# One projection job of a hybrid attention trunk moved from between small jobs to the middle of six wide ones

### What is the reference?

```python
h = rms_norm(x, g_mix[l])
parts = jnp.split(h @ w_in[l], IN_SPLITS, axis=-1)
a_q, a_k, a_v, b_cq, b_ckv, b_kr = parts[:6]
c_parts = parts[6:6 + 3 * N_C_GROUPS]          # three groups of (q, k, v), 512 columns each
m_q, gate_pre = parts[6 + 3 * N_C_GROUPS:]
# A: banded attention; B: latent attention, q and kv each through a second small projection
q_up = (rms_norm(b_cq, b_qa_norm[l]) @ b_w_uq[l])     # 384 rows
kv_up = (rms_norm(b_ckv, b_kva_norm[l]) @ b_w_ukv[l]) # 256 rows
# C: dilated attention in three groups, dilation 1, 4, 16
for g, (win, dil) in enumerate(C_PATTERNS):
    cq, ck, cv = c_parts[3 * g:3 * g + 3]
    qc = apply_rope(rms_norm(cq...), cos_h, sin_h); kc = apply_rope(rms_norm(ck...), cos_h, sin_h)
    o_g, lse_g = dilated_group(qc, kc, cv..., win, dil)
# M: attention of m_q into the projected memory tokens (mk, mv)
y = jnp.einsum('bsnc,ncd->bsnd', o, w_branch[l])
x = x + jnp.einsum('bsnd,de->bse', sigmoid(gate_pre + b_gate) * y, w_out[l])
x = x + jnp.square(jax.nn.relu(rms_norm(x, g_mlp[l]) @ w_up[l])) @ w_down[l]
```

### What was edited?

The job for the values of C's third group (`vC2`) no longer stands between B's two query jobs and B's two key and value jobs. It now stands after three of the six jobs for C's queries and keys. Its values are staged in M's values (`vM`), which M's heads have read by then, and no longer in the place of C's first keys (`kC0`). The copy waits for M's last product with the values, and C's turned probabilities, which lie in the same place of the buffer, wait for the move. M's heads are placed ahead of these jobs in the code, over a stretch that ends one job of 512 columns earlier on the axis, and B's heads begin that much earlier and have that much longer.

```diff
         last_c = steps[-1]["pv"] if l else None
+        last_b = last_b if l else None
...
-        j = w_in(COL["c"] + 8 * BW, BW)
-        copy_values(j, "vC2", "mix", True, stage="kC0", after=last_c)
         for i in range(2):
             j = pieces("b_w_ukv", B_C, i * 512, 512, l, "lat", chunk0=3)
...
         b_from = axis[0] + 10.0
+        pt_free["M"] = last_b
+        spread(heads_of(l, "M", M_H), m_from + 10, b_from)
+        pt_free["B"] = steps[-1]["pv"]
         for g in range(C_G):
             for part in range(2):
+                if (g, part) == (1, 1):
+                    j = w_in(COL["c"] + 8 * BW, BW)
+                    copy_values(j, "vC2", "mix", True, stage="vM", after=steps[-1]["pv"])
                 j = w_in(COL["c"] + (3 * g + part) * BW, BW)
...
         gates_from = axis[0]
-        pt_free["M"] = pt_free["C"]
-        spread(heads_of(l, "M", M_H), m_from + 10, b_from)
-        pt_free["B"] = steps[-1]["pv"]
         spread(heads_of(l, "B", B_H), b_from, gates_from - 4.0)
-        pt_free["C"] = steps[-1]["pv"]
+        pt_free["C"], last_b = moved["vM"], steps[-1]["pv"]
...
-        values = {"vA": v_a, "vM": v_m, "vC0": v_c[:, 0], "vC1": home_of("qC0"), "vC2": home_of("kC0")}
+        values = {"vA": v_a, "vM": v_m, "vC0": v_c[:, 0], "vC1": home_of("qC0"), "vC2": v_m}
...
                     act.wait_ge(set_free[job.j % 2], set_value(job))
-                    of = home_of(a["stage"])
+                    of = values[a["dest"]]
```

### Where does the old version spend its time?

The page is one execution under the profiler, slowest core; times in us unless marked ns, Lnnn a source line. Parts: engine busy times, 40 slices in busy tenths (PEclk is TensorE's granted clock), DMA queues, the critical chain, the costliest instruction groups (busy, mean ns, idle before and its releaser), DMA issues.

```text
span 1197.8 us, 17195 instructions
## 1 busy us (share of the span) xinstructions
PE 1184.3 (99%) x6184; PEld 984.4 (82%) x6184; DVE 819.1 (68%) x1319; ACT 694.6 (58%) x1063; POOL 151.6 (13%) x128
## 2 busy tenths in 40 slices
PE   8999999999999999999999999999999999999998
PEld 7888888878888888888888888887788888888887
DVE  5878889896766664444567788898876666554444
ACT  5676776655544465555466677666554545545453
POOL 5511324210000000000011133232000000000000
PEclk9999999999999999999999999999999999999999
DMA  9555644464466555565656455445545655556653
GB/s 258 174 162 164 171 132 123 142 202 136 159 215 200 179 176 186 183 189 185 196 162 194 145 162 153 140 139 164 162 152 153 190 185 184 178 184 185 191 180 103
DMA packets 112497, 204.67 MB, mean 171 GB/s; under 512 B 10272, under 2 KB 18976, under 8 KB 112416
## 3 DMA queue, kind: packets, MB, share of 16 engines
q1 hardware_dynamic: 106128, 194.64, 53.2%
q10 hardware_dynamic: 5744, 8.92, 2.4%
q0 software_dynamic: 544, 0.03, 0.1%
HBM read 200.41 MB, written 1.05 MB: 168 GB/s over the span
## 4 chain that ended last, share of the span: by engine, by line
PE 98%; DMA 1%; ACT 0%; issue 0%; DVE 0%; ACTq 0%
PE ps_d L1430 24%; PE ps_d L1432 23%; PE ps_d L1431 23%; PE ps_b L1430 5%; PE ps_b L1431 5%; PE ps_b L1432 5%; PE ps_b L1459 4%; PE ps_b L1483 3%; PE ps_b L1517 3%; PE ps_b L1491 2%; DMA xs<-in_x_dram 1%; PE ps_d L1402 0%; DVE w_lo L1170 0%; ACT k_c L1068 0%; ACT q_c L1068 0%
## 5 line engine op out<-in xcount | busy, mean ns | idle before, releaser
L1170 DVE TENSOR_TENSOR w_lo<-raw,w_hi 128x1024 fp32r<-128x1024 f32 (+4 forms) x381 | 451.9, 1191 | 286.1 <-ACT w_hi L991 284.7
L991 ACT ACTIVATE w_hi<-raw 128x1024 fp32r<-128x1024 f32 (+4 forms) x381 | 391.3, 1028 | 393.9 <-PE ps_d L1432 288.7
L1430 PE MATMUL ps_d<-w_hi,h_hi 128*128 128x512 f32 (+3 forms) x704 | 279.3, 397 | 2.0 <-DVE w_lo L1170 2.0
L1432 PE MATMUL ps_d<-w_hi,h_lo 128*128 128x512 f32 (+3 forms) x704 | 267.1, 379 | 0.0
L1431 PE MATMUL ps_d<-w_lo,h_hi 128*128 128x512 f32 (+3 forms) x704 | 266.7, 379 | 0.0
L1430 PE MATMUL ps_d<-w_hi,r_hi 128*128 128x512 f32 (+1 forms) x552 | 218.8, 396 | 0.0
L1432 PE MATMUL ps_d<-w_hi,r_lo 128*128 128x512 f32 (+1 forms) x552 | 214.1, 388 | 0.0
L1431 PE MATMUL ps_d<-w_lo,r_hi 128*128 128x512 f32 (+1 forms) x552 | 213.9, 388 | 0.0
L1430 PEld LDWEIGHTS ps_d<-w_hi,h_hi 128*128 128x128 f32 x704 | 132.4, 188 | 27.6 <-issue 4.8
L1432 PEld LDWEIGHTS ps_d<-w_hi,h_lo 128*128 128x128 f32 x704 | 132.2, 188 | 25.0
L1431 PEld LDWEIGHTS ps_d<-w_lo,h_hi 128*128 128x128 f32 x704 | 132.7, 188 | 20.7
(11 more groups left out here) (163 smaller groups left out, 1196.8 us busy)
## 6 DMA issues: line engine op xcount, KB each, us to landing
raw<-in_w_in_dram SPq DMA_DIRECT2D x151, 512.0 KB, 3.6
raw<-in_w_up_dram SPq DMA_DIRECT2D x64, 512.0 KB, 3.7
raw<-in_w_down_dram SPq DMA_DIRECT2D x64, 512.0 KB, 3.9
raw<-in_w_branch_dram SPq DMA_DIRECT2D x32, 512.0 KB, 3.8
raw<-in_m_w_kv_dram SPq DMA_DIRECT2D x16, 512.0 KB, 5.5
raw<-in_w_out_dram SPq DMA_DIRECT2D x16, 512.0 KB, 3.9
early<-in_b_gate_dram ACTq DMA_DIRECT2D x16, 256.0 KB, 3.8
raw<-in_w_in_dram SPq DMA_DIRECT2D x8, 384.0 KB, 3.6
```

The lines of the kernel that those rows point to most:

```text
L991: nc.scalar.activation(w_hi[:, u % RING, 0:kn, 0:cn], raw[:, u % RAW, 0:kn, 0:cn], ACT.Copy).then_inc(hi_split, 1)
L1170: nc.vector.tensor_tensor(w_lo[:, u % RING, 0:kn, 0:cn], raw[:, u % RAW, 0:kn, 0:cn], w_hi[:, u % RING, 0:kn, 0:cn].bitcast(F32), ALU.subt ...
L1430: nc.tensor.matmul(o, hi[:, a["c"], cut], wh, start=a["first"], stop=False)
L1432: last = nc.tensor.matmul(o, lo[:, a["c"], cut], wh, start=False, stop=a["last"])
```

### How fast was the old version?

| what | value |
|---|---|
| median time (3 runs) | 1199.15 us |
| profiled execution | 1200.15 us, span 1197.8 us |
| TensorE (PE) busy | 1184.3 us, 99% of the span |
| VectorE (DVE) busy | 819.1 us, 68% |
| ScalarE (ACT) busy | 694.6 us, 58% |
| granted TensorE clock, mean | 0.999 |
| chain that ended last | PE 98%, DMA 1% |
| `w_lo` (L1170, DVE) | 381 instructions, mean 1191 ns |
| starts of 512-column matmuls at 229.66 and 234.44 us, 21 apart | 0.228 us from one to the next |
| values of C's third group: ACT copies from the accumulators into `k_c` (L1100) | 4, first and last at 138.9 and 729.4 us |
| their DMA (L1108, `v_c<-k_c`) | 8, median 0.616 us to issue, 5.2 us to land |

### What was predicted before the run?

The prediction took TensorE to bound the kernel, busy 1184.3 of 1197.8 us. From 1199.2 us it took off 5.0 for waits won back and added 1.6 for new delay: 1195.8 us, range 1192.5 to 1200.5.

### Did it help?

New time over old: 0.994, so faster.

The changed kernel took 1191.92 us, the median of 4 runs (1191.04 to 1193.14), against 1199.63 us of the kernel before timed beside it: a ratio of 0.994, 95% interval 0.9928 to 0.9953.

A forecast was written before the change was run, and what follows sets the result against it.

The forecast's parts named there:

- the mechanism that was forecast: At the end of the C jobs: the moved values' job lets VectorE catch up, winning back most of 5.3 us.
- the change removes no matmuls: On TensorE: the moved job keeps its 48 matmuls, some 10.9 us a layer, and only changes place.
- the idle time that the profile lists: On TensorE: only its idle time can be won, 13.5 us in all, 5.3 us where the change acts.
- VectorE running late under its load: End of the six C jobs: VectorE, busy 18.43 of 20 us, causes TensorE's gaps of about 1.0 and 1.4 us.
- the job's low VectorE load: Amid the C jobs: about 4.8 us of VectorE work in 10.9 us of matmuls, giving some 6 us to catch up.
- the crowded stretch of B's small jobs: Before the first C job: B's small jobs and M's heads packed closer, some delay, 0.5 to 1 us a layer.
- The density forecast there: Up to the first C job: VectorE and ScalarE busy about 34 of 37 us, or 92%, after the move.
- late splits: Rival: the denser stretch stalls TensorE, 2 us more a layer than C jobs give back, 1203 us; slower by over 0.2%: 0.16.
- 5.3 us of listed waits: TensorE, two layers: 2.8 us for C's last keys, 2.0 for low halves of weights, 0.5 for a C query.

### Why was the prediction right in its direction and wrong in its cause and its size?

The kernel came out faster, as forecast, but not by the mechanism that was forecast, so the right direction was luck. The main cause of the 7.7 us (1199.63 to 1191.92 us) is that moving the job and the heads together gave the engines' fixed orders another sequence, in which two long waits a layer, and a short one, no longer arise. TensorE's listed waits behind the start fell from 5.3 to 0.7 us. At the first place, near 240 us in the first layer, VectorE's copy of B's last output no longer comes up before B's last product is done, so the low halves behind it are in time: putting that copy behind two low halves in the kernel before, and nothing else, took the 2.0 us of waits away and gave 1196.5 us, a ratio of 0.9975. At the second place, near 256 us, a chunk of matmuls now covers the eviction of C's last keys, and ScalarE has no weight split ahead of it: taking that cover from the changed kernel brought 0.83 us of wait a layer back and cost 1.7 us from first to last chunk.

- That the change removes no matmuls was right: 6184 before and after. That it can only win the idle time that the profile lists was not. A run that kept the old order with less work for VectorE (next point) had, as the changed kernel, a mean granted clock of 1.00 in its first 15 us. Against it the changed kernel's TensorE has 4.8 us less idle time (14.0 to 9.2 us) and 1.4 us less busy time (1181.3 to 1179.9 us) for the same matmuls.
- That TensorE's waits come from VectorE running late under its load was the step that failed. With the rotation of C's queries and keys cut to one head of eight in the same order, VectorE had 33 us less to do, and the kernel took 1198.9 us (ratio 0.9996, 0.9987 to 1.0005) with each wait unchanged. The high busy share next to the gaps was no cause. Ahead of the first gap VectorE itself sits idle for 1.31 us, waiting for TensorE, and that had been overlooked.
- That the job's low VectorE load, put into the middle of the C jobs, pays by giving VectorE time failed with it. With the job moved and the heads at their old places the kernel took 1199.94 us (ratio 1.0003), with 6.2 us of waits: the first wait was gone, but TensorE waited 1.68 us a layer just behind the moved job, where VectorE came from a rotation without a break, and the wait for C's keys stood at 1.4 us a layer. With the heads moved and the job left it took 1204.05 us (ratio 1.0046): the low halves were in time there too, but heads waited 5.0 us and the wait for C's keys stood as well. The gain exists only for the two together.
- That the crowded stretch of B's small jobs would give back 0.5 to 1 us a layer failed too. VectorE's busy time from 130 to 150 us rose from 16.34 to 18.09 us, and TensorE has no gap there. (The density forecast there, 38.4 less 4.8 us of work in 37.1 us, is 91% and not 92%.) The delay surfaced at another place: 0.34 us a layer for low halves at 195 us, just behind the moved job. With the heads moved and the job left TensorE did stall near 150 us, but on heads that waited for their own probabilities and not on late splits.
- The size: 5.3 us of listed waits were taken as the most to be won here, and 6.1 us were won from first to last chunk. Measured from the eight transposes before it to the next matmul, a wait costs more than its listed idle. At the first place that is 2.08 us (238.49 to 240.57), against 0.79 us where nothing waits (248.76 to 249.55 in the changed kernel): 1.29 us for a listed 0.99. With VectorE's copy put behind the low halves, and TensorE's order unchanged, the same stretch took 0.85 us, so 1.23 us a layer is shown by a run. For the keys it is 2.43 less 0.79, 1.64 us for a listed 1.40, but this excess is only read from the timeline: bringing a listed 0.83 us back there cost no more than 0.86 us a layer. With 0.50 us a layer for the query, taken in the same way, that makes 6.9 us over two layers, and the changed kernel keeps 1.2 us of it: 5.7 of the 6.1 us. The rest of the measured 7.7 lies within the interval of the ratio, which runs from 5.6 to 8.6 us of gain, and is not shown to be the change's.

The Trainium skill, Perfetto Trace Analysis, section Optimization Strategy, says to take the gaps of the engine that matters and to look for the semaphore it waits on and the instruction that updates it. This case agrees, in two steps: the instruction that updates it (`w_lo`) was itself standing behind another one (the copy, ahead of which VectorE was idle for 1.31 us), and that one named the cause. The Trainium skill, Perfetto Trace Analysis, section Optimization Strategies, says of an idle matmul engine: "optimize those engines that are blocking the critical path". Here that meant the engine's order and not its work: 33 us less work for the engine that the wait names left the time as it was (ratio 0.9996), and one swap in its order gave a ratio of 0.9975.

It stays open why the placing brings this whole sequence about only when job and heads move together. That the wait for the C query goes was not tested by a run of its own. That the stage in M's values plays no part is argued only: no listed wait of TensorE names the move out of the old stage in the kernel before, and none names the one out of the new in the changed kernel.

### What carries over to other kernels?

Where engines run in an order fixed ahead of time, follow a wait one queue further than the engine it names: see whether that engine was busy or stood idle at an earlier instruction of its own order. A busy share near 90% beside a gap proves nothing by itself; a run that takes work off that engine without touching any order tells load from order for the price of a line. A change of the placing is worth what its whole new sequence gives: its halves can be worth nothing (1.0003) and a loss (1.0046), and together a gain (0.994).

### What did the runs show of the hardware that was not expected?

- From start to start, a wait on TensorE took 0.2 to 0.3 us more than the idle time listed for it (1.29 for 0.99, 1.64 for 1.40 us). One of them was taken away with TensorE's order unchanged, and that gave 1.23 us for the listed 0.99. The busy times of both kernels read 99%.
- With nothing in between, TensorE stands idle for 0.83 us between transposes and the scores that read them after ScalarE's two evictions. A chunk of six matmuls (1.54 us from its first start to that of the scores) hides it whole: no wait is listed there.
- The same order of instructions took 2.5 us more or less by its first 15 us alone: spans of 1197.8 us with a mean granted clock of 0.89 there, and of 1195.3 us with 1.00 (the run with less VectorE work), which agree to 0.05 us from first to last chunk. The first chunk began at 14.73 and at 12.28 us. With the job alone moved the clock was 0.89 as well and the chunk began at 12.89 us, so the clock is not shown to be the whole of it.
